# Small loads moved ahead of two weight units, and a reordered first level of the delta-rule inverse

### Which function is being tuned?

```python
decay = jnp.exp(jnp.where(incl, G[..., :, None] - G[..., None, :], -jnp.inf))
kb = k * beta[..., None]
L = jnp.where(strict, jnp.einsum('bhncd,bhnsd->bhncs', kb, k) * decay, 0.0)
rhs = jnp.concatenate([v * beta[..., None], kb * jnp.exp(G)[..., None]], axis=-1)
sol = lax.linalg.triangular_solve(L + jnp.eye(CHUNK, dtype=F32), rhs, left_side=True, lower=True)
```

### What does the change do?

The small loads are issued behind four units instead of six, and TensorE transposes the parameters behind its third unit. In the gdn layers the groups go in the order 0, 2, 1, 3 on all engines and in all levels; the filler ahead of the transposes is gone; the transposes of groups 0 and 2 stand around the last head's scores; those of groups 1 and 3 stand inside level 1, and the masking, block copies and first inverses of groups 1 and 3 are interleaved with level 1 of groups 0 and 2.

```diff
+GROUPS = (0, 2, 1, 3)
...
-                    if layer == 0 and n == 1:
+                    if layer == 0 and n == 2:
                         params_to_columns()
...
+                gdn_transpose(layer, GROUPS[0])
                 gdn_scores(layer, 7)
-                stay_awake(FILL["masked"])
-                for g in (0, 2, 1, 3):
-                    gdn_transpose(layer, g)
+                gdn_transpose(layer, GROUPS[1])
                 for lv in range(1, 7):
-                    for g in range(4):
+                    for n, g in enumerate(GROUPS):
+                        if lv == 1 and n >= 2:
+                            gdn_transpose(layer, g)
                         b = psum.claim(pe, "cx", layer, lv, g)
...
-                        if g:
-                            gdn_correct(layer, lv, g - 1)
-                    gdn_correct(layer, lv, 3)
+                        if n:
+                            gdn_correct(layer, lv, GROUPS[n - 1])
+                    gdn_correct(layer, lv, GROUPS[3])
...
-                    if layer == 0 and n == RING - 1:
+                    if layer == 0 and n == HI:
                         small_loads()
...
-                for lv in range(6):
-                    for q in (0, 2, 1, 3) if lv == 0 else range(4):
-                        pool.wait_ge(...)
+                early, late = GROUPS[:2], GROUPS[2:]
+                steps = [(lv, q) for of in (early, late) for lv in range(2) for q in of]
+                for lv, q in steps + [(lv, q) for lv in range(2, 6) for q in GROUPS]:
+                    pool.wait_ge(...)
...
-                    if h in (5, 7):
-                        for g in ((0, 2) if h == 5 else (1, 3)):
+                    if h == 5:
+                        for g in GROUPS[:2]:
                             diagonal_blocks(g)
...
+                first(GROUPS[0])
+                product(1, GROUPS[0])
+                diagonal_blocks(GROUPS[2])
+                first(GROUPS[1])
+                diagonal_blocks(GROUPS[3])
+                product(1, GROUPS[1])
+                for g in GROUPS[2:]:
+                    first(g)
+                    product(1, g)
+                for lv in range(2, 7):
+                    for g in GROUPS:
+                        product(lv, g)
...
                 scores(7)
-                for g in (1, 3):
+                for before, g in zip(GROUPS[:2], GROUPS[2:]):
+                    corrected(1, before)
                     first_inverse(g)
                 for lv in range(1, 7):
-                    for g in range(4):
+                    for g in GROUPS[2:] if lv == 1 else GROUPS:
+                        corrected(lv, g)
```

More of the change, by code:

```diff
@@ L1409, in _ @@
                 g.memset(inv[:, 16:32, 0:HALF2], 0.0).then_inc(*pool_gdn.tick("cleared", layer))
-                for lv in range(6):
-                    for q in (0, 2, 1, 3) if lv == 0 else range(4):
[L1412 to L1416, removed]
+                early, late = GROUPS[:2], GROUPS[2:]
+                steps = [(lv, q) for of in (early, late) for lv in range(2) for q in of]
+                for lv, q in steps + [(lv, q) for lv in range(2, 6) for q in GROUPS]:
+                    pool.wait_ge(*(act_gdn.at("blocks", layer, q) if lv == 0 else
+                                   dve_gdn.at("XT", layer, 0, q) if lv == 1 else pe_gdn.at("cx", layer, lv - 1, q)))
+                    g.tensor_tensor(lb_masked[:, 4 * q:4 * q + 4, :], lb[:, 4 * q:4 * q + 4, :],
+                                    level64[:, lv:lv + 1, :].to_broadcast([P, 4, HALF2]), ALU.mult)\
+                        .then_inc(*pool_gdn.tick("masked", layer, lv, q))
         @block.scalar
@@ L1709, in gdn, with first @@
                     run(s, d, d, ACT.Exp, "decay", layer, h)
-                    if h in (5, 7):
-                        for g in ((0, 2) if h == 5 else (1, 3)):
+                    if h == 5:
+                        for g in GROUPS[:2]:
                             diagonal_blocks(g)
-                for g in (0, 2, 1, 3):
+                def first(g):
                     act.wait_ge(*pe_gdn.at("transposed", layer, g))
@@ L1717, in gdn, with product @@
                     psum.release(s, "transposed", layer, g)
-                for lv in range(1, 7):
-                    for g in range(4):
[L1720 to L1724, removed]
+                def product(lv, g):
+                    act.wait_ge(*pe_gdn.at("cx", layer, lv, g))
+                    rows_of = slice(0 if lv < 6 else HALF2, HALF)
+                    run(s, flat(cx[rows_of, 4 * g:4 * g + 4, :]), psum.bank("cx", layer, lv, g)[rows_of, 0:T], ACT.Copy,
+                        "cx", layer, lv, g)
+                    psum.release(s, "cx", layer, lv, g)
+                first(GROUPS[0])
[10 more added lines that the diff above has]
+                        product(lv, g)
                 for what, t in (("u0", 0), ("u1", 1)):
@@ L2264, in gdn, with corrected @@
                     if h >= 6:
-                        first_inverse(2 * (h - 6))
+                        first_inverse(GROUPS[h - 6])
                 scores(7)
-                for g in (1, 3):
+                def corrected(lv, g):
+                    dve.wait_ge(*pe_gdn.at("z", layer, lv, g))
+                    b = psum.bank("z", layer, lv, g)
+                    if lv < 5:
+                        X = xx[:, g, :, :, :].rearrange("p two j n -> p (two j n)")
+                        tt(s, X, X, b[:, :], ALU.subtract, "X", layer, lv, g)
+                    elif lv == 5:
+                        tt(s, group(g, 0), group(g, 0), b[:, 0:T], ALU.subtract, "X", layer, lv, g)
+                        for r in blocks:
+                            tt(s, inv[r, 16 + 4 * g:16 + 4 * g + 4, r], xx[r, g, 1, :, :],
+                               b[r, T:2 * T].rearrange("p (h n) -> p h n", h=4), ALU.subtract, "XT", layer, lv, g)
+                    else:
+                        ts(s, inv[0:HALF2, 16 + 4 * g:16 + 4 * g + 4, HALF2:HALF], b[0:HALF2, 0:T].rearrange("p (h n) -> p h n", h=4),
+                           -1.0, ALU.mult, None, None, "XT", layer, lv, g)
+                    psum.release(s, "z", layer, lv, g)
```

### What did one profiled run look like?

One profiled execution on the slowest core, in us unless ns is written; L12 is line 12 of the kernel. 1 busy time (PEld: TensorE's weight loads), 2 busy tenths in 40 slices (PEclk: granted clock), 3 DMA queues, 4 the chain that ended last, 5 costly groups with the idle time before them and its releaser, 6 DMA issues.

```text
span 2260.9 us, 35399 instructions
## 1 busy us (share of the span) xinstructions
PE 2150.9 (95%) x14293; PEld 1855.8 (82%) x14293; DVE 1496.6 (66%) x1961; ACT 877.7 (39%) x1119; POOL 176.5 (8%) x150
## 2 busy tenths in 40 slices
PE   7999999999999999999899999989879998979999
PEld 6988788898788788888798878869469997748998
DVE  5957654778744758544795664454578886387887
ACT  2244444332444322444314444434453334453332
POOL 4720000000000000000262100000100000010000
PEclk9999999999999999999999999989699999989999
DMA  7511655551655543555452165536025554403552
GB/s 214 169 56 59 203 187 186 171 185 59 199 186 186 166 155 114 197 190 169 142 181 70 40 207 189 189 101 200 15 84 177 186 186 134 144 10 131 187 185 94
DMA packets 265605, 333.81 MB, mean 148 GB/s; under 512 B 16492, under 2 KB 228593, under 8 KB 265473
## 3 DMA queue, kind: packets, MB, share of 16 engines
q1 hardware_dynamic: 265473, 331.93, 45.4%
HBM read 330.84 MB, written 1.05 MB: 147 GB/s over the span
## 4 chain that ended last, share of the span: by engine, by line
PE 87%; DVE 7%; ACT 2%; issue 2%; SPq 1%; POOL 0%; DMA 0%; DVEq 0%; ACTq 0%
PE bank L551 45%; PE bank L523 29%; PE bank L969 2%; PE bank L1024 1%; DVE w_lo L1947 1%; PE bank L585 1%; PE bank L742 1%; PE bank L895 1%; ACT w_hi L1467 1%; ACT xh L1421 1%; ACT stat L1421 1%; PE bank L848 1%; SPq L1216 1%; PE bank L595 1%; DVE xt L1911 1%
## 5 line engine op out<-in xcount | busy, mean ns | idle before, releaser
L1947 DVE TENSOR_TENSOR w_lo<-ring,w_hi 128x2048 fp32r<-128x2048 f32 (+3 forms) x293 | 620.2, 2119 | 356.9 <-ACT w_hi L1467 354.5
L1467 ACT ACTIVATE w_hi<-ring 128x2048 fp32r<-128x2048 f32 (+1 forms) x222 | 417.8, 1882 | 469.7 <-PE bank L551 287.5
L551 PE MATMUL bank<-w_lo,xh 128*128 128x512 f32 x992 | 268.7, 393 | 0.0
L551 PE MATMUL bank<-w_hi,xh 128*128 128x512 f32 x896 | 241.9, 392 | 15.9 <-ACT xh L1421 9.3
L523 PE MATMUL bank<-xh,w_lo 128*128 128x256 f32 (+2 forms) x1880 | 244.9, 283 | 0.0
L523 PE MATMUL bank<-xh,w_hi 128*128 128x256 f32 (+1 forms) x1816 | 241.6, 286 | 0.0
L551 PE MATMUL bank<-w_hi,xl 128*128 128x512 f32 x896 | 241.1, 391 | 0.0
L523 PE MATMUL bank<-xl,w_hi 128*128 128x256 f32 (+1 forms) x1816 | 236.4, 283 | 0.0
L523 PEld LDWEIGHTS bank<-xh,w_hi 128*128 128x128 f32 (+1 forms) x1816 | 229.0, 191 | 6.7 <-issue 3.3
L523 PEld LDWEIGHTS bank<-xh,w_lo 128*128 128x128 f32 (+2 forms) x1880 | 231.9, 188 | 1.9
L523 PEld LDWEIGHTS bank<-xl,w_hi 128*128 128x128 f32 (+1 forms) x1816 | 224.9, 190 | 0.7
(11 more groups left out here) (316 smaller groups left out, 2468.7 us busy)
## 6 DMA issues: line engine op xcount, KB each, us to landing
ring<-in_ffn_w_in_dram SPq DMA_DIRECT2D x264, 512.0 KB, 4.5
ring<-in_ffn_w_down_dram SPq DMA_DIRECT2D x88, 512.0 KB, 4.2
ring<-in_gdn_w_in_dram SPq DMA_DIRECT2D x64, 512.0 KB, 5.0
ring<-in_ffn_w_out_dram SPq DMA_DIRECT2D x44, 512.0 KB, 3.8
ring<-in_w_in_dram SPq DMA_DIRECT2D x36, 512.0 KB, 4.4
ring<-in_hgrn_w_in_dram SPq DMA_DIRECT2D x32, 512.0 KB, 4.5
ring<-in_gla_w_in_dram SPq DMA_DIRECT2D x24, 512.0 KB, 4.7
ring<-in_gdn_w_out_dram SPq DMA_DIRECT2D x16, 512.0 KB, 4.4
```

The source lines that it names most:

```text
L551: m = nc.tensor.matmul(bank[:, 0:width], xin[:, k0 + k, rows_of], w[:, k, c * width:(c + 1) * width], start=(first and step == 0 and k == ...
L1467: nc.scalar.activation(high_part(u)[:, 0:n], ring[:, u % RING, 0:n], ACT.Copy).then_inc(*act_hi.tick())
L1947: v.tensor_tensor(w_lo[:, u % RING, 0:share], w[:, 0:share], high[:, 0:share], ALU.subtract).then_inc(*dve_lo.tick())
```

### How fast was the old version?

| what | value |
|---|---|
| median of three runs | 2257.52 us (2256.95 to 2263.33) |
| profiled execution, its own time | 2262.64 us |
| its span | 2260.9 us |
| TensorE busy | 2150.9 us, 95% |
| VectorE / ScalarE / GpSimd busy | 66% / 39% / 8% |
| chain that ended last | TensorE 87%, VectorE 7%, ScalarE 2% |
| issue of the small loads, from and to | 14.26 us, 28.26 us |
| issue of the fifth weight unit | from 7.99 us |
| first layer's inverse, transposes to the end of level 6 | 153.22 to about 189.1 us |

### What was expected?

The prediction took TensorE, 95% busy and 87% of the chain of waits, to bound the kernel. It summed 2257.5 - 3.7 (start) + 6 (two inverses) = 2259.8 us, range 2253 to 2266.

### What happened to the run time?

Change in run time: +0.20%.

| | before | after |
|---|---|---|
| median of 16 runs | 2261.43 us (2255.72 to 2263.33) | 2264.88 us (2257.97 to 2270.91) |
| ratio, 95% interval | | 1.0020 (1.0012 to 1.0028) |
| profiled execution, its own time | 2262.64 us | 2257.97 us |

The change made the kernel 0.2% slower: 4.5 us by the ratio (2.7 to 6.3), 3.45 us by the medians. The profiled execution after is the fastest of its 16 (TensorE's mean granted clock was 0.980 in it, 0.973 to 0.979 in the others), so the two profiles are compared by stretch and not by span. The forecast started from a median of three runs, 2257.52 us; the median of the kernel before is 2261.43 us over 16 runs.

The account below looks back on a forecast made before the run.

Parts of the forecast that it names:

- 6 us lost in two inverses: Inverse, each of two layers: 6.0 us of TensorE idle replace 2.9 us, so 3 us lost per layer, 6 in all.
- its base: Time of the kernel before from which the forecast started: 2257.5 us.
- the order on VectorE: Inverse: VectorE makes each later group's first inverse only after an earlier group's correction; TensorE waits around both groups' transposes.
- The single waits: Inverse, TensorE: 1.9 us before the second group's first level; 1.35 us before and 0.7 after each later group's transposes.
- What they replaced: Inverse: removed fillers of 1.9 us and roughly 1 us of waits at the transposes, 2.9 us together.
- The mis-sized term of the inverse: Inverse: gaps without fillers let TensorE's clock fall, one level of 5.9 us at half clock per layer, about 2271 us.
- its strongest way to slower: The same falling clock in the inverse, giving about 2271 us; slower as a whole had chance 0.17.
- The mis-sized term of the start: Start: of the 7.96 us parameter wait, 3.7 us lastingly gained, with the sixth unit's products at about 47.2 us.

### Why was the prediction right in its direction, and where its terms were off?

The prediction was 2.3 us slower, 3.7 us won at the start against 6 us lost in two inverses. Measured were 4.5 us slower (2.7 to 6.3), by a ratio of 1.0020 (1.0012 to 1.0028). In us the forecast, 2259.8, lies 5.1 below the measured 2264.88; 3.9 of that is its base, a median of three runs.

- **Main cause: the order on VectorE.** Said was that the new lists are serial: VectorE forms the first inverse of a later group only behind its correction (the subtraction of `z`) for an earlier one, so that level 1 gets longer by 3 us in each gdn layer. In the profile of the first layer the way from the last head's row broadcast to level 2 grew from 14.14 to 17.63 us, 3.5 us at full clock. TensorE waited 2.4 us for the first inverses of the later groups and 2.9 us for ScalarE's copies, where before it had waited 0.5 us and run 1.9 us of fillers (products whose result nothing reads). With the first inverses of the later groups put back ahead of all corrections, and nothing else changed, the way shrank to 14.78 us in both layers and the kernel fell to 0.9990 of the time before (0.9979 to 1.0000).
- **The single waits were about right.** Forecast were 1.9 us for ScalarE's copy of the second group, then 1.35 us before and 0.7 us after the transposes of each later group; the rows show 1.72, 1.21 and 0.56 us. What they replaced was overrated (2.9 us forecast, 2.4 us in the rows), and the rest of the 3.5 us is not traced to one row.
- **The mis-sized term of the inverse: the clock.** The prediction had a falling clock only as its strongest way to slower, one level at half clock in each layer, 5.9 us each. It did fall, but in the fourth layer only, and it cost 2.2 us: the way to level 2 took 19.80 us there and 17.63 in the first layer, and 16 transposes took 1.12 instead of 0.68 us at a granted clock of 0.57. With the inverse changed alone it fell in the same place; with fillers in the waits, or with the first inverses early, it did not. So the two inverses lost 3.5 + 5.5 = 9.0 us in the profile instead of 6.
- **The mis-sized term of the start.** Said was that the parameter wait would not come back whole, since VectorE's casts hang on ScalarE's chain behind the parameters; the trace confirms it with new waits of 2.65 and 0.94 us on those casts. The gain was put at 3.7 us, worked out from a profile in which the first 16 products took 3.51 us. In the profile of the change they took 2.06 us and the gain was 5.8 us at the sixth unit, 5.5 us at the inverse; with the start changed alone they took 3.58 us and the gain was 3.8 us, with the sixth unit at 47.31 us where 47.2 had been forecast. The chain was thus read rightly; left out was that its gain hangs on how fast the first products run. Timed, the start alone was 6.6 us faster (3.6 to 9.3).

The two misses have opposite signs and partly cancel, so the sum came nearer than its terms.

The terms read in the profile of the change, -5.5 + 9.0, give 3.5 us, inside the measured 2.7 to 6.3. Its span, though, is 4.6 us shorter than the one before. The reason lies in a stretch from the end of the fourth layer into the fifth that the change does not touch. Between the same two VectorE instructions there, before, then after (us, span; busy time of TensorE, its weight loads, VectorE, ScalarE, GpSimd; granted clock; DMA):

```profile
1472.70:1715.20 242.50, 213.13 (x1183) 168.76 (x1182) 146.79 (x220) 110.24 (x195) 7.62 (x6) 0.88 0.33 104
```

```profile
1474.70:1709.60 234.90, 201.41 (x1182) 164.54 (x1182) 147.80 (x220) 110.12 (x195) 7.60 (x6) 0.93 0.34 107
```

The clock stood longer at its lower level before. This stretch took one of two lengths in all six profiles: about 242.6 us before, with the inverse changed alone and with the first inverses early, but 234.8 to 235.0 us in the whole change, with the start changed alone and with the waits filled. So neither part of the change decides it. Outside the stretch the start alone is 4.8 us shorter than before, the inverse alone 7.8 us longer, and the whole change 2.9 us longer, which is their sum within 0.1 us; with the first inverses early it is 4.6 us shorter, 7.5 us better than the whole change, about what the two inverses won back (2.85 + 5.02 us). Timed, the two parts give -6.6 + 7.2 = 0.6 us, each uncertain by about 2.7 us, and the whole change 4.5 us. How often the timed runs had either length is not on record, so some of these differences may come from that stretch and not from the change; the profiles give no sign that the two parts act on each other.

On the clock: the longest wait in the fourth layer's level 1 before the clock fell was 1.72 us, and TensorE was busy for 6.51 us of the 10 us ahead of it. The Trainium skill, "TensorE: Matmul & The Clock Gate", section "A second HAM failure mode: psum-queue depth-cycling", tells of a kernel in which frequent short idles between groups of matmuls made the clock gate swing between its two levels. The fourth layer fits it in part: the granted clock fell there once, to 0.57 over 8 us. The first layer had the same waits and kept 1.00, and why it did is open.

### What carries over to other kernels?

Moving work of later groups between the steps of earlier groups only helps if each engine's list lets the later group pass: here a 0.42 us operation whose mask was ready at 150.80 us ran at 155.59 us because its engine's list put it behind a correction that waited for TensorE. For each interleaving, write down the chain that one group now takes through all lists, and compare it with the idle time that it is meant to fill. A wait that is removed at the start is won back only down to the next chain that hung on it (here 3.8 to 5.8 of 7.96 us), so follow that chain before counting the whole wait as gain.

### What was not expected of the hardware?

The clock fell in the fourth layer's inverse, and in the first layer's not, in both profiled kernels that keep the unfilled serial order (granted clock 0.57 over 8 us, 1.00 in the first layer). The speed of the very first products also varied from one execution to another, 2.04 to 3.58 us for the same 16 matmuls. Before, this vanished behind the parameter wait; after, it moves the sixth unit by 2.0 us (47.31 against 45.29 us). In all four profiles with the new start the single wait of 2.65 us ahead of the fifth unit was followed by a lower clock (0.50 from 36.6 to 40.0 us in the whole change), and 16 products that otherwise took 2.08 us took 3.44 to 3.65. And one stretch that no edit touched took 242.6 us in three profiles and 234.8 to 235.0 us in the other three, at a granted clock of 0.88 and 0.93: a difference larger than the change itself.
